# Gate and up of a SwiGLU layer as two-by-two block products, seven in place of eight

## The chip, the cores and the metric

One core of one Trainium2 chip runs the whole program. The metric is the device time of one execution in microseconds (us). TensorE multiplies matrices; VectorE, ScalarE and GpSimd work element by element; SyncE issues the transfers (DMA) between DRAM and SBUF. TensorE writes its sums into PSUM, eight banks of 512 fp32 values in each of 128 partitions. Each engine takes its own instructions in order and waits for others at semaphores.

## The reference

A trunk of two layers works on 1152 tokens (1024 of a prompt and 8 x 16 of running streams) of 1024 features. The first layer mixes by gated linear attention, the second by banded attention. Behind each mixer stands the feed-forward part, with 2816 inner features:

```
def _rmsnorm(x, g):
    y = x * lax.rsqrt(jnp.mean(x * x, axis=-1, keepdims=True) + EPS)
    return y * g

def _swiglu(h, wg, wu, wd):
    return (jax.nn.silu(h @ wg) * (h @ wu)) @ wd

for l in range(DEPTH):
    ...
    h = h + o
    h = h + _swiglu(_rmsnorm(h, norm_ffn[l]), ffn_w_gate[l], ffn_w_up[l], ffn_w_down[l])
```

All tensors are fp32. Only the feed-forward part is touched.

## The kernel before

The residual stream `S.res` lies in SBUF, features on partitions: 8 chunks of 128 features by 1152 tokens. The kernel is a row of phases with a barrier of all engines between them: load, input projection, linear attention ("gla", "go"), feed-forward `f0`, attention ("att", "ao"), feed-forward `f1`, store.

TensorE multiplies in the fp32r format, which holds fewer bits than fp32. So each operand is split into a rounded part (`hi`, a cast on ScalarE) and the rest (`lo`, a subtraction on GpSimd, some on VectorE), and `product` makes three matmuls of each pair of operands:

```
def product(pe, out, w_hi, w_lo, x_hi, x_lo, first, last):
    pe.matmul(out, w_hi, x_hi, start=first, stop=False)
    pe.matmul(out, w_lo, x_hi, start=False, stop=False)
    return pe.matmul(out, w_hi, x_lo, start=False, stop=last)
```

`ffn` begins with `Norm`: squares on ScalarE, their sums on VectorE, the sum over features and the spread of 1/rms over the partitions by small matmuls, then the normalised input in chunks of 384 tokens, each rounded and split into `S.x_hi` and `S.x_lo`. TensorE's first product waits for the first 8 chunks.

Then 11 trips, each over two tiles of 128 inner features. A tile of gate and up takes 3 groups of 384 tokens x 2 matrices x 8 chunks x 3 matmuls = 144 matmuls with 384 columns. ScalarE takes silu of gate (L715), VectorE multiplies by up (L806), ScalarE rounds (L719) and GpSimd splits (L744) the inner features, which stay in SBUF. Down of the two tiles follows in the same trip: 3 groups x 8 output chunks x 2 tiles x 3 = 144 matmuls, and VectorE adds each of the 24 sums to `S.res` (L813). A ring of six places takes the weights: SyncE fetches 512 KB units (L115), ScalarE rounds them (L132), GpSimd splits them (L137). In all a layer has 22 x 144 = 3168 matmuls for gate and up and 1584 for down.

The functions that the diff touches, and what calls them:

Of the kernel before, what the change touches and what calls it, by code (L numbers as in the profile page):

```python
# [20 lines left out]
P = 128  # L21
# [57 lines left out]
def f32(ap):  # L79
    return ap.bitcast(F32)  # L80
# [583 lines left out]
def ffn(nc, S, tag, gain, w_gate, w_up, w_down):  # L664

    HT, SL, ST, BANKS = 2, 6, 3, 4
    trips = D_FF // P // HT
    PAIRS_B = HT * NG
    DOWN_B = NG * DK
    with semaphores(nc) as sem:  # L670
        pair_filled = sem(f"{tag}_pair_filled")
        gated = sem(f"{tag}_gated")
        pair_drained = sem(f"{tag}_pair_drained")
        hid_rounded = sem(f"{tag}_hid_rounded")
        hid_split = sem(f"{tag}_hid_split")
        down_filled = sem(f"{tag}_down_filled")
        down_drained = sem(f"{tag}_down_drained")
        with ExitStack() as ctx:
            ring = weight_ring(nc, sem, ctx, tag, SL, ST)
            hid_hi = ctx.enter_context(nc.sbuf_tensor(f"{tag}_hid_hi", [P, HT, TOK], F32R))  # L680
            hid_lo = ctx.enter_context(nc.sbuf_tensor(f"{tag}_hid_lo", [P, HT, TOK], F32R))
            gate = ctx.enter_context(nc.sbuf_tensor(f"{tag}_gate", [P, 2, GRP], F32))
            hid = ctx.enter_context(nc.sbuf_tensor(f"{tag}_hid", [P, 2, GRP], F32))
            ps = ctx.enter_context(nc.psum_tensor(f"{tag}_pair_ps", [P, 2, 2, 512], F32))
            dps = ctx.enter_context(nc.psum_tensor(f"{tag}_down_ps", [P, BANKS, 512], F32))
            norm = Norm(nc, S, sem, ctx, f"{tag}_norm", gain, dps[:, 0, :], [dps[:, 1 + t, :GRP] for t in range(NG)])
            block = ctx.enter_context(nc.Block())
            columns = [w.rearrange("(k p) n -> p k n", p=P) for w in (w_gate, w_up)]

            @block.sync  # L690
            def _(sp):
                with sp.Fori(0, trips) as it:
                    for j in range(SL):
                        f = j // 2 if j < 2 * HT else j - 2 * HT
                        if j < 2 * HT:
                            src = columns[j % 2][:, :, bass.ds(it * (HT * P) + f * P, P)]
                        else:
                            src = w_down[bass.ds(it * (HT * P) + f * P, P), :]
                        fetch_unit(sp, ring, it * SL + j, j, src)

            @block.scalar
            def _(act):
                def gate_up(it, f):
                    for j in (2 * f, 2 * f + 1):

                        act.wait_ge(pair_filled, it * PAIRS_B + (f + 1) * NG)
                        round_unit(act, ring, it * SL + j, j, it * (SL // ST) + j // ST)

                def hidden(it):
                    for g in range(PAIRS_B):  # L710
                        f, t = divmod(g, NG)
                        act.wait_ge(pair_filled, it * PAIRS_B + (PAIRS_B + g + 1))

                        act.wait_ge(pair_drained, it * PAIRS_B + (g + 1))
                        act.activation(gate[:, g % 2, :], ps[:, g % 2, 0, :GRP], ACT.Silu).then_inc(gated, 1)  # L715
                        act.wait_ge(pair_drained, it * PAIRS_B + (g + 3))

                        act.wait_ge(down_filled, it * DOWN_B + (t + 1) * DK)
                        act.copy(hid_hi[:, f, t * GRP:(t + 1) * GRP], hid[:, g % 2, :]).then_inc(hid_rounded, 1)  # L719
                        if g == 0:  # L720
                            for j in range(2 * HT, SL):

                                act.wait_ge(down_filled, it * DOWN_B + DOWN_B)
                                round_unit(act, ring, it * SL + j, j, it * (SL // ST) + j // ST)

                norm.scalar(act)
                gate_up(0, 0)
                norm.round(act)
                for f in range(1, HT):
                    gate_up(0, f)  # L730
                hidden(0)
                with act.Fori(1, trips) as it:
                    for f in range(HT):
                        gate_up(it, f)
                    hidden(it)

            @block.gpsimd
            def _(pool):
                def hidden(it):
                    for g in range(PAIRS_B):  # L740
                        f, t = divmod(g, NG)
                        pool.wait_ge(hid_rounded, it * PAIRS_B + (g + 1))
                        cols = slice(t * GRP, (t + 1) * GRP)
                        pool.tensor_tensor(hid_lo[:, f, cols], hid[:, g % 2, :], f32(hid_hi[:, f, cols]),  # L744
                                           ALU.subtract).then_inc(hid_split, 1)
                        if g == 0:
                            for j in range(2 * HT, SL):
# [1446 lines left out]
```

## Time and profile before

| | |
|---|---|
| median of 3 runs | 3267.63 us (3267.23 to 3272.99) |
| the profiled execution | 3271.86 us, span 3270.2 us |
| TensorE matmul busy | 3016.9 us (92%), 18260 matmuls |
| VectorE, ScalarE, GpSimd busy | 945.4, 789.1, 772.1 us |
| mean granted TensorE clock | 0.948 |
| DMA | 222.10 MB, mean 68 GB/s |

The span runs from the first to the last instruction. The granted clock is a share of 2.4 GHz; 0.50 is 1.2 GHz. Matmuls are pipelined, so the duration of one is a latency, and what one costs is the distance to the start of the next.

### The profile page before, as it was taken

How to read it: one execution, taken by the hardware profiler on the slowest of the kernel's cores; microseconds unless marked ns; L12 is line 12 of the kernel's file. 1: busy time of each engine (PE TensorE's matmuls, PEld its weight loads, DVE VectorE, ACT ScalarE, POOL GpSimd, SP SyncE). 2: the span in 40 equal slices, each digit the busy share in tenths (PEclk: the TensorE clock that was granted, in tenths of full speed). 3: DMA queues.
4: the chain of work that ended last, by engine and by line, in shares of the span. 5: the costliest groups of instructions: out<-in, count | busy, mean ns of one | idle time of the engine just before them, and what ended most of it. 6: DMA issues, size and time to landing. Idle time of an engine off the chain costs nothing. (4 is left out here: it accounts for less than half of the span.)

```text
span 3270.2 us, 46111 instructions
## 1 busy us (share of the span) xinstructions
PE 3016.9 (92%) x18260; PEld 2863.1 (88%) x18260; DVE 945.4 (29%) x1895; ACT 789.1 (24%) x1431; POOL 772.1 (24%) x513
## 2 busy tenths in 40 slices
PE   6999788797999999999889999984979999999997
PEld 6999667697999999999778787863979999999996
DVE  5111244414222222222523433342142222222224
ACT  3100153304111111111333434343041111111112
POOL 1212022304322223222221212101042322222220
PEclk8999777898999999999989999997989999999998
DMA  8423222302111111110312334335021111111101
GB/s 146 125 86 91 81 101 83 97 0 59 50 53 38 38 38 51 39 38 19 123 42 86 114 111 129 87 107 199 0 58 39 52 51 38 38 38 51 38 19 58
DMA packets 255539, 222.10 MB, mean 68 GB/s; under 512 B 20528, under 2 KB 236672, under 8 KB 254928
## 3 DMA queue, kind: packets, MB, share of 16 engines
q1 hardware_dynamic: 250560, 211.32, 22.2%
q10 hardware_dynamic: 4880, 9.44, 0.8%
q8 instruction: 64, 1.05, 0.1%
q14 instruction: 35, 0.29, 0.0%
HBM read 176.08 MB, written 60.37 MB: 72 GB/s over the span
## 5 line engine op out<-in xcount | busy, mean ns | idle before, releaser
L143 PE MATMUL f_pair_ps<-f_x_hi,f_w_hi 128*128 128x384 f32 x2112 | 708.3, 335 | 13.3 <-POOL f_x_lo L367 13.3
L145 PE MATMUL f_pair_ps<-f_x_lo,f_w_hi 128*128 128x384 f32 x2112 | 707.9, 335 | 0.0
L144 PE MATMUL f_pair_ps<-f_x_hi,f_w_lo 128*128 128x384 f32 x2112 | 707.9, 335 | 0.0
L143 PEld LDWEIGHTS f_pair_ps<-f_x_hi,f_w_hi 128*128 128x128 f32 x2112 | 398.3, 189 | 15.0 <-issue 15.0
L744 POOL TENSOR_TENSOR f_hid_lo<-f_hid,f_hid_hi 128x384 fp32r<-128x384 f32 x132 | 133.9, 1015 | 1142.0 <-ACT f_hid_hi L719 1142.0
L144 PEld LDWEIGHTS f_pair_ps<-f_x_hi,f_w_lo 128*128 128x128 f32 x2112 | 398.3, 189 | 0.0
L145 PEld LDWEIGHTS f_pair_ps<-f_x_lo,f_w_hi 128*128 128x128 f32 x2112 | 398.1, 188 | 0.0
L806 DVE TENSOR_TENSOR f_hid<-f_gate,f_pair_ps 128x384 f32<-128x384 f32 x132 | 73.2, 554 | 1020.8 <-ACT f_gate L715 1020.8
L813 DVE TENSOR_TENSOR res<-res,f_down_ps 128x384 f32<-128x384 f32 x528 | 292.6, 554 | 245.9 <-PE f_down_ps L145 245.9
L145 PE MATMUL f_down_ps<-f_hid_lo,f_w_hi 128*128 128x384 f32 x1056 | 353.0, 334 | 0.0
L143 PE MATMUL f_down_ps<-f_hid_hi,f_w_hi 128*128 128x384 f32 x1056 | 353.0, 334 | 0.0
L144 PE MATMUL f_down_ps<-f_hid_hi,f_w_lo 128*128 128x384 f32 x1056 | 353.0, 334 | 0.0
L137 POOL TENSOR_TENSOR f_w_lo<-f_stage,f_w_hi 128x1024 fp32r<-128x1024 f32 x132 | 314.6, 2404 | 133.0 <-ACT f_w_hi L132 132.3
L715 ACT ACTIVATE f_gate<-f_pair_ps 128x384 f32<-128x384 f32 x132 | 65.0, 492 | 1147.6 <-PE f_pair_ps L145 1147.6
L143 PE MATMUL in_ps<-in_x_hi,in_w_hi 128*128 128x384 f32 x600 | 203.7, 339 | 18.9 <-POOL in_w_lo L137 17.4
L144 PE MATMUL in_ps<-in_x_hi,in_w_lo 128*128 128x384 f32 x600 | 203.2, 339 | 0.0
L145 PE MATMUL in_ps<-in_x_lo,in_w_hi 128*128 128x384 f32 x600 | 202.8, 338 | 0.0
L143 PEld LDWEIGHTS f_down_ps<-f_hid_hi,f_w_hi 128*128 128x128 f32 x1056 | 198.3, 188 | 0.0
L144 PEld LDWEIGHTS f_down_ps<-f_hid_hi,f_w_lo 128*128 128x128 f32 x1056 | 198.3, 188 | 0.0
L145 PEld LDWEIGHTS f_down_ps<-f_hid_lo,f_w_hi 128*128 128x128 f32 x1056 | 198.3, 188 | 0.0
L132 ACT CAST f_w_hi<-f_stage 128x1024 fp32r<-128x1024 f32 x132 | 132.3, 1049 | 91.8 <-DMA f_stage<-in_ffn_w_up 88.3
L143 PEld LDWEIGHTS in_ps<-in_x_hi,in_w_hi 128*128 128x128 f32 x600 | 114.6, 191 | 20.1 <-POOL in_w_lo L137 11.1
(241 smaller groups left out, 4448.1 us busy)
## 6 DMA issues: line engine op xcount, KB each, us to landing
f_stage<-in_ffn_w_gate SPq DMA_DIRECT2D x44, 512.0 KB, 3.8
f_stage<-in_ffn_w_up SPq DMA_DIRECT2D x44, 512.0 KB, 3.8
f_stage<-in_ffn_w_down SPq DMA_DIRECT2D x44, 512.0 KB, 3.3
gla_rows<-in_sums SPq DMA_DIRECT2D x24, 576.0 KB, 3.2
in_stage<-in_gla_w_in SPq DMA_DIRECT2D x25, 512.0 KB, 4.5
att_w_stage<-in_w_kv SPq DMA_DIRECT2D x16, 512.0 KB, 5.0
att_k_cache<-in_cache_k SPq DMA_DIRECT2D x64, 128.0 KB, 2.4
att_v_cache<-in_cache_v SPq DMA_DIRECT2D x64, 128.0 KB, 3.9
```

The source lines that it names most:

```text
L132: act.copy(r.hi[:, j % r.slots, :], r.stage[:, j % r.stages, :]).then_inc(r.rounded, 1)
L137: pool.tensor_tensor(r.lo[:, j % r.slots, :], r.stage[:, j % r.stages, :], f32(r.hi[:, j % r.slots, :]), ALU.subtract).then_inc(r.split, 1)
L143: pe.matmul(out, w_hi, x_hi, start=first, stop=False)
L144: pe.matmul(out, w_lo, x_hi, start=False, stop=False)
L145: return pe.matmul(out, w_hi, x_lo, start=False, stop=last)
L715: act.activation(gate[:, g % 2, :], ps[:, g % 2, 0, :GRP], ACT.Silu).then_inc(gated, 1)
L744: pool.tensor_tensor(hid_lo[:, f, cols], hid[:, g % 2, :], f32(hid_hi[:, f, cols]), ALU.subtract).then_inc(hid_split, 1)
L806: dve.tensor_tensor(hid[:, g % 2, :], gate[:, g % 2, :], ps[:, g % 2, 1, :GRP], ALU.mult).then_inc(pair_drained, 1)
L813: dve.tensor_tensor(h, h, dps[:, g % BANKS, :GRP], ALU.add).then_inc(down_drained, 1)
```

## The change

The weights of one tile of gate and up, taken together, are a matrix of two by two blocks: rows gate and up, columns the first and the second four chunks of the 1024 features. The input is a matrix of two by two blocks as well: rows the two halves of the features, columns two groups of 288 tokens. There are two such sets of tokens, b = 0 and b = 1, 576 tokens each. The four block sums of the result take eight block products in the plain way. The change makes them of seven products of sums of blocks: `s1` to `s4` are sums of weight blocks, `t1` to `t4` sums of input blocks, and the results are put together from the products by the seven adds of `MADE` and `PARTS`. A block product is 4 chunks x 3 matmuls with 288 columns. So a tile takes 7 x 2 x 12 = 168 matmuls with 288 columns.

The input blocks and sums are made once a layer, at its start, in the order of `tokens(b)`. `schedule` runs the first and the last tile set after set, and the 20 in between with the sets taking turns. PSUM banks go round by eight (`BANKS`), and `bank_free` holds TensorE until the bank's last user is done.

`S.res` is written to DRAM at the start, and its place then holds weights and sums; it comes back piece by piece (`fetch_res`) at the start of down. The inner features go to DRAM (`hid_rows`) tile by tile and come back for down, which now follows all 22 tiles of gate and up, in four runs of 4, 6, 6 and 6 tiles; within a run a unit is one output chunk, with 3 sums in PSUM. Down keeps its 1584 matmuls with 384 columns, and VectorE's adds to `S.res` fall from 264 to 96 a layer. The loops are written out in place of `Fori`.

The diff, cut to its core:

```diff
 def ffn(nc, S, tag, gain, w_gate, w_up, w_down):
...
+    NB = 288
+    FT = D_FF // P
+    KH = DK // 2
...
+    RUNS = [range(0, 4), range(4, 10), range(10, 16), range(16, 22)]
+    HS = 14
+    UNITS = [(c, m) for c in range(len(RUNS)) for m in range(DK)]
...
+    ORDER = (1, 5, 6, 2, 7, 3, 4)
+    A_ORDER = ("a11", "s1", "s2", "a12", "s3", "s4", "a22")
...
+    def schedule(i):
+        if i in (0, LAST):
+            return [(n, b) for b in range(2) for n in range(7)]
+        return [(n, b) for n in range(7) for b in range(2)]
...
+    SEQ = [(i, n, b) for i in range(FT) for n, b in schedule(i)] + [(u, t) for u in range(len(UNITS)) for t in range(NG)]
+    DONE = {x: count + 1 for count, x in enumerate(SEQ)}
+    BANKS = [0, 1, 2, 3, 4, 5, 0, 2, 3, 6, 7, 4, 5, 0] + [q % 8 for q in range(14, len(SEQ))]
+    EARLIER = {x: max((o for o in range(q) if BANKS[o] == BANKS[q]), default=None) for q, x in enumerate(SEQ)}
...
+    MADE = ("u", "v", "c11", "w", "c22", "c12", "c21")
+    FINAL = {5: "c22", 6: "u", 2: "c11", 7: "w", 3: "c12", 4: "c21"}
...
+            def gu_free(engine, i, n):
+                o = 7 * i + n - R
+                if o >= 0:
+                    engine.wait_ge(product_done, passed(o // 7, o % 7))
+                elif gu_slot(i, n) >= R_OUT:
+                    res_free(engine)
+            def res_free(engine):
+                engine.wait_ge(x_made, STEPS[1, "b21"])
+                engine.wait_ge(spilled, 16)
...
+                def fetch_pair(i):
+                    if i >= 2:
+                        sp.wait_ge(w_split, 7 * (i - 1))
+                    elif i == 1:
+                        res_free(sp)
+                    for u in range(2):
+                        sp.dma_start(raw[i % 2][:, u, :].rearrange("p (k n) -> p k n", n=P),
+                                     columns[u][:, :, i * P:(i + 1) * P]).then_inc(raw_in[i % 2], 16)
...
+                def fetch_down(u):
+                    c, m = UNITS[u]
+                    sp.wait_ge(w_split, 7 * (FT - 1) if u < 2 else 7 * FT + u - 1)
...
+                fetch_pair(0)
+                sp.dma_start(S.res_rows, S.res[:]).then_inc(spilled, 16)
+                for i in range(FT):
+                    if i < LAST:
+                        fetch_pair(i + 1)
+                    else:
+                        for u in range(2):
+                            fetch_down(u)
+                    if i:
+                        for b in range(2):
+                            store_hidden(i - 1, b)
+                for k in RUNS[0]:
+                    fetch_hidden(k)
+                store_hidden(LAST, 0)
+                sp.wait_ge(w_split, 7 * FT)
+                for m in (0, 1, 4, 5):
+                    fetch_res(m)
+                sp.wait_ge(product_done, max(end_of_place(slot) for slot in range(R_OUT, R)))
+                for m in (2, 3):
+                    fetch_res(m)
+                store_hidden(LAST, 1)
+                for b in range(2):
+                    sp.wait_ge(stored[b], 16 * FT)
+                for m in (6, 7):
+                    fetch_res(m)
+                for u in range(2, len(UNITS) + 2):
+                    c, m = UNITS[u - 2]
+                    if c + 1 < len(RUNS) and m < len(RUNS[c + 1]):
+                        fetch_hidden(RUNS[c + 1][m])
+                    if u < len(UNITS):
...
+                def split_weight(i, n):
+                    name = A_ORDER[n]
+                    pool.wait_ge(w_rounded, 7 * i + n + 1)
+                    after = {"s1": "s2", "s2": "s4"}.get(name)
+                    if after:
+                        pool.wait_ge(w_summed if i else first_sums, 4 * max(i - 1, 0) + SUMS.index(after) + 1)
+                    pool.tensor_tensor(gu_weight(1, i, n), gu_sum(i, n) if name in SUMS else gu_raw(i, name),
+                                       f32(gu_weight(0, i, n)), ALU.subtract).then_inc(w_split, 1)
...
+                def split_x(b, o):
+                    pool.wait_ge(x_rounded, ROUNDS[b, o])
+                    after = {"t1": "t2", "t2": "t4"}.get(o)
+                    if after:
+                        pool.wait_ge(x_made, STEPS[b, after])
+                    pool.tensor_tensor(x_place(1, b, o), x_place(2, b, o), f32(x_place(0, b, o)),
+                                       ALU.subtract).then_inc(x_low, 1)
...
+                for u in range(1, len(UNITS) + 1):
+                    c, m = UNITS[u - 1]
+                    if u < len(UNITS):
+                        split_down(u)
+                    if c + 1 < len(RUNS) and m < len(RUNS[c + 1]):
+                        split_hidden(RUNS[c + 1][m])
...
+                def bank_free(x):
+                    if EARLIER[x] is None:
+                        return
+                    old = SEQ[EARLIER[x]]
+                    if len(old) == 2:
+                        pe.wait_ge(added, NG * old[0] + old[1] + 1)
+                    elif ORDER[old[1]] == 1:
+                        pe.wait_ge(p1_kept[old[2]], old[0] + 1)
+                    else:
...
+                for i in range(FT):
+                    for n, b in schedule(i):
+                        o = B_ORDER[n]
+                        if b == 0:
+                            pe.wait_ge(w_split, 7 * i + n + 1)
+                        if i == 0 and o in BY_DVE:
+                            pe.wait_ge(x_made, STEPS[b, f"low {o}"])
+                        if i == 0 and o not in BY_DVE:
+                            pe.wait_ge(x_low, LOWS[b, o])
+                        bank_free((i, n, b))
...
+                for u, (c, m) in enumerate(UNITS):
+                    pe.wait_ge(w_split, 7 * FT + u + 1)
+                    if m == 0:
+                        pe.wait_ge(hid_split, RUNS[c][-1] + 1)
+                    for t in range(NG):
...
+                def keep_p1(i, b):
+                    act.wait_ge(product_done, DONE[i, 0, b])
+                    if i:
+                        act.wait_ge(hid_done[b], 2 * i)
+                    act.copy(sets[b][:, P1, :], bank(i, 0, b)).then_inc(p1_kept[b], 1)
...
+                for n in range(7):
+                    round_weight(0, n)
+                act.wait_ge(summed_ps, KH)
+                act.activation(rms[:], sums_ps, ACT.Sqrt, bias=S.eps[:], scale=1.0 / D).then_inc(rooted, 1)
+                for b in range(2):
+                    for o in B_ORDER[:2]:
+                        round_x(b, o)
+                    if b:
+                        res_free(act)
+                    keep_p1(0, b)
+                    for o in B_ORDER[2:]:
+                        round_x(b, o)
+                ahead(0, 0, 1)
+                for h in range(2):
+                    gate(0, 0, h)
+                ahead(0, 2, 3, 4)
...
+                for i in range(1, LAST):
+                    for b in range(2):
+                        keep_p1(i, b)
+                    ahead(i, 0, 1, 2)
+                    for b in range(2):
+                        gate(i, b, 0)
+                    ahead(i, 3, 4)
+                    for b in range(2):
+                        gate(i, b, 1)
+                    ahead(i, 5, 6)
...
+                def low(b, o, after):
+                    dve.wait_ge(x_rounded, ROUNDS[b, o])
+                    dve.wait_ge(x_made, STEPS[b, after])
+                    dve.tensor_tensor(x_place(1, b, o), x_place(2, b, o), f32(x_place(0, b, o)),
+                                      ALU.subtract).then_inc(x_made, 1)
...
+                def tokens(b):
+                    normalise(b, "b11", 0, b)
+                    normalise(b, "b12", 0, 2 + b)
+                    difference(b, "t1", "t3", "b11", "b12")
+                    low(b, "b11", "t1")
+                    if b:
+                        for name in ("u", "v", "c11"):
+                            add(0, 0, name)
+                    normalise(b, "b22", 1, 2 + b)
+                    normalise(b, "b21", 1, b)
+                    difference(b, "t2", "b22", "t1", "b22")
+                    difference(b, "t4", "b21", "t2", "t2")
+                    low(b, "b21", "t4")
+                    if b:
+                        for name in ("w", "c22", "c12", "c21"):
+                            add(0, 0, name)
+                    difference(b, "t3", "b22", "t3")
+                    low(b, "b22", "t3")
+                    low(b, "t4", "t4")
...
+                PARTS = {"u": (6, P1, U), "v": (5, U, GATE + 1), "c11": (2, P1, GATE), "w": (7, U, W), "c22": (5, W, P1),
+                         "c12": (3, GATE + 1, GATE + 1), "c21": (4, W, U)}
+                def add(i, b, name):
+                    product_, old, new = PARTS[name]
+                    n = ORDER.index(product_)
+                    dve.wait_ge(product_done, DONE[i, n, b])
+                    if name == "u":
+                        dve.wait_ge(p1_kept[b], i + 1)
+                        if i:
+                            dve.wait_ge(stored[b], 16 * i)
+                    before = {"v": "u", "w": "v", "c22": "w", "c12": "v", "c21": "w"}.get(name)
+                    if before:
+                        dve.wait_ge(made[b], 7 * i + MADE.index(before) + 1)
...
+                def hidden(i, b, h):
+                    dve.wait_ge(silu[b], 2 * i + h + 1)
+                    dve.wait_ge(made[b], 7 * i + MADE.index("c22" if h else "c21") + 1)
+                    g = sets[b][:, GATE + h, :]
...
+                for i in range(1, LAST):
+                    ahead(i, "s1", "s2")
+                    for name in ("u", "v", "c11"):
+                        for b in range(2):
+                            add(i, b, name)
+                    ahead(i, "s3")
+                    for name in ("w", "c22"):
+                        for b in range(2):
+                            add(i, b, name)
+                    ahead(i, "s4")
+                    for name in ("c12", "c21"):
+                        for b in range(2):
+                            add(i, b, name)
+                    for h in (1, 0):
+                        for b in range(2):
+                            hidden(i, b, h)
...
+        S.hid_rows = dram("hid_rows", [D_FF // P, P, TOK])
...
-        with ExitStack() as phase:
-            operands(nc, S, phase, "f0")
-            ffn(nc, S, "f0", G_FFN0, a["ffn_w_gate"][0], a["ffn_w_up"][0], a["ffn_w_down"][0])
+        ffn(nc, S, "f0", G_FFN0, a["ffn_w_gate"][0], a["ffn_w_up"][0], a["ffn_w_down"][0])
...
```

## Rows read from the trace of the kernel before

**Rows 1.** By stretch: length, busy PE PEld DVE ACT POOL, clock, DMA, GB/s.

```profile
733.90:762.40 28.50, 8.89 (x24) 5.74 (x24) 23.48 (x40) 18.11 (x26) 10.87 (x7) 0.53 0.33 93
762.40:1588.30 825.90, 825.80 (x4752) 825.51 (x4752) 192.97 (x350) 137.62 (x212) 230.08 (x140) 1.00 0.13 39
2402.10:3229.00 826.90, 826.75 (x4752) 826.46 (x4752) 193.06 (x350) 137.71 (x212) 230.10 (x140) 1.00 0.13 39
```

**Rows 2.** Time line of TensorE in f0, first and last of 57: start, us.

```profile
780.00 0.34 PE L143 MATMUL f_pair_ps<-f_x_hi,f_w_hi 128*128 128x384 f32 x1
...
789.71 0.34 PE L145 MATMUL f_pair_ps<-f_x_lo,f_w_hi 128*128 128x384 f32 x1
```

**Rows 3.** Time line of TensorE in the attention, first and last of 24.

```profile
1902.04 0.28 PE L143 MATMUL att_sums_ps<-att_wv_hi,att_x_hi 128*128 128x256 f32 x1
...
1904.79 0.28 PE L145 MATMUL att_sums_ps<-att_wv_lo,att_x_hi 128*128 128x256 f32 x1
```

**Rows 4.** Time line, f0's end and start: VectorE behind TensorE, TensorE behind VectorE.

```profile
1587.91 0.34 PE L145 MATMUL f_down_ps<-f_hid_lo,f_w_hi 128*128 128x384 f32 x1
1588.28 0.56 DVE L813 TENSOR_TENSOR res<-res,f_down_ps 128x384 f32<-128x384 f32 x1 [0.49 <-PE f_down_ps L145]
...
739.69 0.56 DVE L336 TENSOR_TENSOR f_norm_acc<-f_norm_acc,f_norm_work 128x384 f32<-128x384 f32 x1
740.17 0.55 DVE L331 TENSOR_TENSOR f_norm_acc<-f_norm_work 128x384 f32<-128x384 f32 x1
...
740.31 0.37 PE L313 MATMUL f_down_ps<-ones,f_norm_acc 128*128 128x1 f32 x1 [6.43 <-DVE f_norm_acc L336]
```

**Rows 5.** Time line of TensorE, its first products in f0.

```profile
762.45 0.66 PE L143 MATMUL f_pair_ps<-f_x_hi,f_w_hi 128*128 128x384 f32 x1 [6.39 <-POOL f_x_lo L367]
762.90 0.52 PE L144 MATMUL f_pair_ps<-f_x_hi,f_w_lo 128*128 128x384 f32 x1
763.22 0.52 PE L145 MATMUL f_pair_ps<-f_x_lo,f_w_hi 128*128 128x384 f32 x1
```

**Rows 6.** Groups by line and shape: busy us, mean ns of one, idle before.

```profile
L813 DVE TENSOR_TENSOR res<-res,f_down_ps 128x384 f32<-128x384 f32 x528 | 292.6, 554 | 245.9 <-PE f_down_ps L145 245.9
L1291 DVE TENSOR_TENSOR mix_least<-mix_least,mix_soft 128x1152 f32<-128x1152 f32 x4 | 5.4, 1357 | 11.7 <-ACT mix_soft L1153 11.7
L132 ACT CAST f_w_hi<-f_stage 128x1024 fp32r<-128x1024 f32 x132 | 132.3, 1049 | 91.8 <-DMA f_stage<-in_ffn_w_up 88.3 <-DMA f_stage<-in_ffn_w_down 3.5
...
L137 POOL TENSOR_TENSOR f_w_lo<-f_stage,f_w_hi 128x1024 fp32r<-128x1024 f32 x132 | 314.6, 2404 | 133.0 <-ACT f_w_hi L132 132.3
L744 POOL TENSOR_TENSOR f_hid_lo<-f_hid,f_hid_hi 128x384 fp32r<-128x384 f32 x132 | 133.9, 1015 | 1142.0 <-ACT f_hid_hi L719 1142.0
```

**Rows 7.** The normalising in f0 (time line), and splits of its result (ns min/median/max).

```profile
754.28 1.65 DVE L360 SCALAR_TENSOR_TENSOR f_norm_work<-res,gains,f_down_ps 128x384 f32<-128x384 f32 x3
...
L367 POOL TENSOR_TENSOR f_x_lo<-f_norm_work,f_x_hi x30: 993/1250/1347, 756.5 to 2412.8; 128x384 fp32r<-128x384 f32 x30
L367 DVE TENSOR_TENSOR f_x_lo<-f_norm_work,f_x_hi x18: 545/750/1167, 755.9 to 2412.1; 128x384 fp32r<-128x384 f32 x18
```

**Rows 8.** DMA issues: count, KB each, median us to landing.

```profile
gla_rows<-in_sums SPq DMA_DIRECT2D x24, 576.0 KB, 3.2
...
res_rows<-res SPq DMA_DIRECT2D x1, 4608.0 KB, 17.1
```

**Rows 9.** Attention: a wait, two stretches, TensorE's waits in the second (total, times, longest).

```profile
1862.63 0.66 PE L1833 MATMUL att_turn_ps<-ident,att_probs 128*128 128x128 f32 x2 [2.16 <-ACT att_o L1968]
...
1862.20:1865.70 3.50, 3.06 (x15) 3.10 (x16) 0.42 (x1) 2.40 (x7) 2.38 (x1) 0.51 0.09 25
1986.00:2213.00 227.00, 211.04 (x1693) 170.76 (x1692) 92.89 (x273) 100.55 (x271) 26.49 (x31) 1.00 0.36 108
...
PE att_turn_ps L1833 <- ACT att_p_turned L1960: 5.1, 5, 1.1
PE att_turn_ps L1833 <- ACT att_o L1968: 4.0, 2, 2.3
```

More of the change, by code:

```diff
@@ L726, in _ @@
[L726 to L747, printed above, removed]
-                                split_unit(pool, ring, it * SL + j, j)
-                pool.sem_inc(ring.split, ST)
-                for j in range(2):
-                    split_unit(pool, ring, j, j)
-                norm.gpsimd(pool)
-                for j in range(2, 2 * HT):
-                    split_unit(pool, ring, j, j)
-                hidden(0)
-                with pool.Fori(1, trips) as it:
-                    for j in range(2 * HT):
-                        split_unit(pool, ring, it * SL + j, j)
-                    hidden(it)
@@ new lines, in _ @@
+                ahead(0, 0, 1)
+                for h in range(2):
+                    gate(0, 0, h)
+                ahead(0, 2, 3, 4)
+                for h in range(2):
+                    gate(0, 1, h)
+                ahead(0, 5, 6)
+                for i in range(1, LAST):
[8 more added lines that the diff above has]
+                    ahead(i, 5, 6)
@@ new lines, in _ @@
+                keep_p1(LAST, 0)
+                round_down(0)
+                gate(LAST, 0, 0)
+                for k in RUNS[0][:2]:
+                    round_hidden(k)
+                gate(LAST, 0, 1)
+                keep_p1(LAST, 1)
+                for k in RUNS[0][2:]:
+                    round_hidden(k)
+                for h in range(2):
+                    gate(LAST, 1, h)
+                for u in range(1, len(UNITS) + 1):
+                    c, m = UNITS[u - 1]
+                    if u < len(UNITS):
+                        round_down(u)
+                    if c + 1 < len(RUNS) and m < len(RUNS[c + 1]):
+                        round_hidden(RUNS[c + 1][m])
@@ new lines, in _ @@
+                PARTS = {"u": (6, P1, U), "v": (5, U, GATE + 1), "c11": (2, P1, GATE), "w": (7, U, W), "c22": (5, W, P1),
[11 more added lines that the diff above has]
+                        dve.wait_ge(made[b], 7 * i + MADE.index(before) + 1)
+                    dve.tensor_tensor(sets[b][:, new, :], bank(i, n, b), sets[b][:, old, :], ALU.add).then_inc(made[b], 1)
@@ new lines, in _ @@
+                for b in range(2):
+                    for name in MADE:
+                        add(LAST, b, name)
+                    for h in (1, 0):
+                        hidden(LAST, b, h)
+                for u, (c, m) in enumerate(UNITS):
+                    if c == 0:
+                        dve.wait_ge(res_in[m], 16)
+                    for t in range(NG):
+                        dve.wait_ge(product_done, DONE[u, t])
+                        h = S.res[:, m, t * GRP:(t + 1) * GRP]
+                        dve.tensor_tensor(h, h, bank(u, t), ALU.add).then_inc(added, 1)
```

339 lines of the change are left out of this document (244 added, 95 removed).

## The prediction

> **What bounds the kernel now.** The profile was read from coarse to fine. First the busy time by stretch [rows 1]: the two feed-forward stretches (f0 and f1) hold 1652.8 of the 3270.2 us, and in them TensorE is busy 825.80 of 825.90 us at a clock of 1.00, which is 2.4 GHz, while VectorE, ScalarE and GpSimd are busy for 17 to 28%. In front of each lie 28.5 us of norm in which TensorE is nearly idle. So inside these stretches only TensorE's own issue counts, and a new wait of TensorE costs all of its length. Then the time line, for what one matmul takes. The rows give 0.33 us, but that is a latency, for they overlap: the 57 starts from 780.00 to 789.71 lie 9.71/56 = 173.4 ns apart [rows 2]. In the attention 24 starts of 256 columns lie 2.75/23 = 119.6 ns apart [rows 3]. The difference is 53.8 ns for 128 columns, 0.42 ns a column, with 12 to 13 ns fixed.
>
> **Term 1, the matmuls.** Gate and up took 22 x 144 = 3168 matmuls of 384 columns a layer, 3168 x 173.4 = 549.3 us. Now it is 22 x 7 products x 2 halves x 12 = 3696 of 288 columns. Between the two rows, 288 columns cost 119.6 + 32 x 0.42 = 133.1 ns, so 491.9 us: **-57.4 us a layer**. Seven eighths of the columns give 10.4%, because the fixed part is paid more often. Down keeps its 1584 matmuls of 384 columns, 274.7 us. The bounds are narrow (proportional to columns 130, by the fixed part of the longer row 133.4).
>
> **Term 2, a wait at the eleventh product of a pair.** A product is now 12 x 133.1 = 1.60 us, a pair of tiles 14 products, 22.4 us. The banks go round by eight, so the eleventh product (block 5, half 0) writes the bank of the third (ORDER 5, half 0). That bank is free only after "c22", for FINAL[5] is "c22", and "c22" can only follow "w", which needs the ninth product. VectorE's order is w half 0, w half 1, c22 half 0, c22 half 1, and w half 1 waits for the tenth product. So the bank that TensorE wants directly after the tenth product comes free two VectorE operations after its end. From rows: VectorE starts 0.37 us after the start of the last 384-column matmul, next to its latency of 0.34; 96 columns fewer make it 0.33. Its next operation starts 0.48 later for 384 elements, so 0.38 for 288. An add of 554 ns at 384 elements is 454 at 288 (554 and 1357 for 384 and 1152 give 1.05 ns an element). TensorE goes on 0.06 after VectorE's end (739.69 + 0.56 to 740.31) [rows 4, 6]. Sum 0.33 + 0.38 + 0.45 + 0.06 = 1.22 us after the start of the last matmul, where the next would have started after 0.13. The first matmul after a wait costs some more: 0.45 in place of 0.32 at half clock [rows 5], so about 0.07 here. That is 1.15 us in each of the 20 pairs in between (the first and the last run half after half, where c22 is long done): **+23 us a layer**. Bounds: 0.9 (18 us) where the adds overlap more, 1.4 (28 us).
>
> The other waits of a pair are covered. The copy of block 1 ends 4 us into a pair and its bank is wanted at 12.8. ScalarE has 7 roundings of 512, about 0.6 each, and 6 short operations, some 7 us; GpSimd 7 splits of 1.29, 9.1 us; VectorE 18 operations of 288 and 4 sums of 512, 10.9 us [rows 6]; a pair lasts 23.5. The tightest is GpSimd's queue: the split of s2 waits for s4, made behind c22 some 18 us into the pair before, and five splits stand behind it, to about 2 us into the pair. TensorE wants the first of these 6.4 us in. Without that cover each would cost its 1.3 us. Fetches and stores of a pair, 1024 and 576 KB, are 6 us at the 4608 KB in 17.1 us of the spill [rows 8].
>
> **Term 3, the first pair.** The matrices are now made from the normalised input in passes, and the first pair uses each as it comes. The statistics are cut differently (seven roundings of weights ahead of the root, nine small multiplies for three larger ones); I see no large shift to either side and leave the start of the normalising at 754.3 [rows 7], with 3 us open both ways. Per half VectorE then has 16 normalisings of 288 elements, about 0.45 us each (three of 384 took 1.65), and 8 passes of 1152 elements at 1.36 [rows 6], 18 us; the roundings of 1152, about 1.2 us each, that it waits for add about 4, and the second half has 7 adds more. Both halves end near 802 if VectorE and GpSimd never hinder each other. They do: with both inputs in SBUF the split took VectorE 545 ns at least, 750 at the median and 1167 at most, GpSimd 993 to 1347 [rows 7]. GpSimd's splits are now 2.68 us long (1.02 for 384 elements and 2.40 for 1024 in the rows before), three a half, 16 us in all; the waits for ScalarE cover about half of that, so with full turns the halves end near 810. TensorE has one product left then, so the pair ends at 804 to 812. Before, as many columns would have ended at 762.45 + 2.0 (slow clock at the start) + 22.4 = 786.8. **+21 us a layer**, the middle of 17 and 25; bounds 12 and 30, with the 3 us of the start and a clock that may stay at half longer.
>
> The Trainium skill (SBUF — State Buffer, Who interferes with whom) says that a VectorE instruction with two SBUF inputs contends with a GpSimd one that reads SBUF, and calls the shared ports an exclusive lock. By a full lock this term would be 25, by none 17; the row's median lies between.
>
> **Term 4, the start of down.** SyncE's queue is in order: the store of the last pair's second half, a wait for its landing, two pieces of the residual, hidden tile 4, then weights of unit 2. After the last product of the pair the adds and the gate take 1.6 us and the store 3.2 (a 576 KB row); then 576 + 576 + 576 + 256 KB at 269 KB a us are 7.4. Rounding (1.2), GpSimd's split of the hidden tile (2.68) and of the weights (1.29), which stand in that order, and about 1 us of issue bring it to 18 us [rows 6, 8]. TensorE has two units of 36 matmuls, 12.5 us, to bridge it: **+6 us a layer**, bounds 0 (transfers overlap) and 10. After that GpSimd needs 4.5 us a unit of 6.2 or 9.4 us, and the round trip through DRAM is hidden.
>
> **Sum.** -57.4 + 23 + 21 + 6 = -7.4 us a layer, -15 for two: 3271.9 of the profiled execution becomes 3257. The median of the runs is 3267.6, 4 us less; on that scale it is **3253 us**.
>
> **Rivals.** (a) *The wait of term 2 doesn't show*, since the adds come early enough: -46, so 3207. For it: TensorE never waits in the old stretch although its banks go round there too [rows 1]. Against it: the order of the adds leaves no slack, by the rows.
> (b) *The first pair takes far longer*: VectorE and GpSimd take turns in full and TensorE, with gaps of 5 to 7 us, stays at 1.2 GHz. Then it is +35 a layer in place of 21: 3281. For it: the clock was 0.53 in the norm before [rows 1], with such gaps. It decides against the change from +28.
> (c) *The clock falls at each new wait.* In the attention a wait of 2.16 us was followed by a stretch at 0.51 of 3.5 us; but in another of 227 us the clock was 1.00 with a wait of 2.3 [rows 9]. At half clock 288 columns cost 240 ns, so 3.5 us lose 1.5; 40 times that is 60: 3313, slower. It decides from a quarter of the waits on. Waits of 1.15 us speak against it; 1.1 was among those of the second stretch.
> The Trainium skill (TensorE: Matmul & The Clock Gate, A second HAM failure mode: psum-queue depth-cycling) tells of small idle times between groups of matmuls that cycle through PSUM banks and make the clock swing. The rows show one fall and one that stayed away.
> (d) *The change doesn't do what it says*: 288 columns still cost 173 ns because the load of the weights, not the columns, sets the pace: 3696 x 0.1734 = 640.9, +149 a layer in place of term 1, 3551. The 119.6 ns of the 256-column rows exclude it nearly.
>
> **How the numbers follow.** Forecast 0.58 (own range 3236 to 3272, from the bounds of terms 2 to 4 that are not all at one end), (a) 0.12, (b) 0.18, (c) 0.08, (d) 0.02, something that saves more 0.02. All low bounds give -57.4 + 18 + 12 + 0 = -27.4 a layer, 3213; all high ones -57.4 + 28 + 30 + 10 = +10.6, 3289. 3216 to 3289 leaves out most of (a), and (c) and (d), some 2 in 10. 0.2% is 6.5 us, about what a measurement of this kernel can tell from no change. The forecast gives faster 0.42, the same 0.13, slower 0.03; (a) and the last are faster, 0.14; (b) lies at the upper edge, 0.03 the same and 0.15 slower; (c) and (d) are slower: 0.56, 0.16, 0.28.
>
> **What would show it.** In f0 after: 288-column starts 133 ns apart (term 1); in 20 pairs a wait of TensorE for a VectorE add, 1.1 to 1.2 us and nowhere else (term 2); the first pair ending some 70 us after ScalarE's first square at 735.4 (term 3); one wait at the third down unit for GpSimd's split (term 4); clock 1.00 from the second pair on. Wrong would make it: waits for weights inside pairs, a clock below 1.00 there, or no wait at the eleventh product.

## The result: slower by 0.4%

Over fifteen runs each, the median rose from 3270.78 us (3267.23 to 3278.66) to **3284.32 us** (3276.31 to 3294.76): ratio **1.0042**, 95% interval 1.003 to 1.0053. The forecast was 3253 and faster. The time lies inside the range given, on the other side of no change. The profiled execution of after took 3282.21 us, span 3280.5, where before's were 3271.9 and 3270.2.

The starts of ScalarE's first square and of TensorE's last matmul of each feed-forward layer split the two spans:

| us | f0 | between f0 and f1 | f1 | behind f1 |
|---|---|---|---|---|
| before | 852.54 | 787.19 | 853.49 | 41.57 |
| after | 859.72 | 785.23 | 859.32 | 40.85 |

So each layer became 5.8 to 7.2 us *longer*, where 7.4 less had been forecast; the rest, whose instructions the change leaves as they were, took 2.7 less. (The stretch between the layers differs by up to 7 us among the kernels of this document, so its 2.0 need not be a gain of the change.) The stretches of f0 in after, which answer to [rows 1] (length, busy time of PE, PEld, DVE, ACT and POOL, clock, DMA share, GB/s):

```profile
733.90:765.90 32.00, 19.73 (x80) 18.00 (x81) 16.87 (x26) 15.94 (x15) 15.67 (x11) 0.62 0.47 181
765.90:816.60 50.70, 30.71 (x168) 28.25 (x168) 43.77 (x49) 16.30 (x17) 23.13 (x8) 0.77 0.16 42
816.60:1289.40 472.80, 452.59 (x3360) 448.49 (x3361) 214.50 (x446) 128.47 (x270) 185.04 (x146) 1.00 0.24 69
1289.40:1311.80 22.40, 22.40 (x170) 22.40 (x169) 11.63 (x20) 7.87 (x12) 13.44 (x6) 1.00 0.64 225
1311.80:1345.60 33.80, 27.52 (x146) 27.20 (x145) 7.99 (x14) 9.90 (x12) 20.02 (x11) 0.90 0.70 248
1345.60:1595.30 249.70, 249.70 (x1442) 249.48 (x1440) 46.58 (x84) 33.52 (x37) 80.46 (x39) 1.00 0.21 67
```

One row of before (825.80 of 825.90 us busy) has become five, and four places can be read off. The norm is 3.5 us longer. The first pair takes 50.7 us with VectorE busy for 43.8 of them and TensorE for 30.7. The twenty pairs in the middle have 20.2 us of TensorE idle at a clock of 1.00 throughout. The start of down has 6.3 us idle and a clock of 0.90. Only the last pair and the rest of down run as TensorE can.

**The wait at the eleventh product** (time line, a pair in the middle; start, length, engine, line, what ended the idle time before):

```profile
927.02 0.29 PE L144 MATMUL f_ps<-f_x_hi,f_w_lo 128*128 128x288 f32 x1
...
927.16 0.29 PE L145 MATMUL f_ps<-f_x_lo,f_w_hi 128*128 128x288 f32 x1
927.49 0.46 DVE L1183 TENSOR_TENSOR res<-f_ps,res 128x288 f32<-128x288 f32 x1 [1.14 <-PE f_ps L145]
927.86 0.45 DVE L1183 TENSOR_TENSOR f<-f_ps,f 128x288 f32<-128x288 f32 x1
928.23 0.45 DVE L1183 TENSOR_TENSOR res<-f_ps,res 128x288 f32<-128x288 f32 x1
...
928.46 0.37 PE L143 MATMUL f_ps<-f_x_hi,f_w_hi 128*128 128x288 f32 x1 [1.01 <-DVE f L1183]
...
928.66 0.29 PE L144 MATMUL f_ps<-f_x_hi,f_w_lo 128*128 128x288 f32 x1
```

Read down: the tenth product's last matmul starts at 927.16; VectorE starts w half 1 0.33 later, c22 half 0 0.37 after that, whose end (927.86 + 0.45 = 928.31) lets TensorE go on at 928.46. From start to start it is 1.30 us where 0.13 is the rule, and the next one is 0.07 late as well: 1.24 us lost. The list of TensorE's waits (total us, times, longest) has these 40 in its first row, together with one of 4.1 us in each first pair. The other rows are those that f has in its matrix products. Before had only two such waits there, for the split of the first input, 13.3 us together.

```profile
PE f_ps L143 <- DVE f L1183: 48.4, 42, 4.1
...
PE f_ps L143 <- POOL f_x_lo L919: 30.8, 12, 7.1
...
PE f_ps L143 <- POOL f_w_lo L911: 11.8, 2, 6.3
...
PE f_ps L143 <- DVE f_x_lo L1121: 7.3, 2, 3.7
```

**The first pair** (time line of VectorE; the rows that answer to [rows 7]):

```profile
755.03 4.13 DVE L1201 TENSOR_SCALAR f_squares<-ident,f_rms 128x128 f32<-128x128 f32 x9
759.41 3.49 DVE L1109 SCALAR_TENSOR_TENSOR f_x_whole<-res,gains,f_ps 128x288 f32<-128x288 f32 x8 [0.25 <-PE f_ps L977]
762.93 1.36 DVE L1116 TENSOR_TENSOR f_x_whole<-f_x_whole 128x1152 f32<-128x1152 f32 x1
...
772.69 2.81 DVE L1121 TENSOR_TENSOR f_x_lo<-f_x_whole,f_x_hi 128x1152 fp32r<-128x1152 f32 x1 [0.88 <-ACT f_x_hi L1038]
775.43 3.79 DVE L1116 TENSOR_TENSOR f_x_whole<-f_x_whole 128x1152 f32<-128x1152 f32 x1
781.50 4.13 DVE L1121 TENSOR_TENSOR f_x_lo<-f_x_whole,f_x_hi 128x1152 fp32r<-128x1152 f32 x2 [2.28 <-ACT f_x_hi L1038]
...
808.92 5.22 DVE L1121 TENSOR_TENSOR f_x_lo<-f_x_whole,f_x_hi 128x1152 fp32r<-128x1152 f32 x2 [2.28 <-ACT f_x_hi L1038]
```

GpSimd over the same time (time line):

```profile
770.87 7.13 POOL L919 TENSOR_TENSOR f_x_lo<-f_x_whole,f_x_hi 128x1152 fp32r<-128x1152 f32 x2 [12.97 <-DVE f_x_whole L1116]
780.48 2.65 POOL L919 TENSOR_TENSOR f_x_lo<-f_x_whole,f_x_hi 128x1152 fp32r<-128x1152 f32 x1 [2.48 <-ACT f_x_hi L1038]
```

The same pass of 1152 elements lasts 1.36 us at 762.93 and 2.81 or 3.79 where the two splits of GpSimd run beside it, which take 7.13 us together. The third split of GpSimd, which starts 1.0 us before VectorE's next pass, takes 2.65, and that pass (the first of the two at 781.50) takes 2.86. VectorE's chain of the first pair is 54.7 us long, from 759.41 to the end of the last pass at 814.14, and the second pair starts at 816.68.

**The statistics** in front of it (time line of TensorE):

```profile
738.91 15.52 PE L972 MATMUL f_ps<-ones,f_squares 128*128 128x1 f32 x72 [5.06 <-DVE f_squares L1196]
758.04 4.21 PE L977 MATMUL f_ps<-f_squares,ones 128*128 128x288 f32 x8 [3.60 <-DVE f_squares L1201]
```

Before, there were three groups like this one, the last of them, 18 records in all:

```profile
748.68 1.44 PE L313 MATMUL f_down_ps<-ones,f_norm_acc 128*128 128x1 f32 x6 [2.74 <-DVE f_norm_acc L336]
```

There the last sums ended at 750.12. Now the squares are summed by 36 products of one column (72 records, two a product), which take TensorE 15.52 us; the root cannot come before 754.43, and nine multiplies (4.13 us) and the products that spread the roots stand between it and the normalising at 759.41.

**The start of down** (time line of TensorE; SyncE's queue over the same time behind it):

```profile
1324.13 0.34 PE L145 MATMUL f_ps<-f_x_lo,f_w_hi 128*128 128x384 f32 x1
1330.76 0.69 PE L143 MATMUL f_ps<-f_x_hi,f_w_hi 128*128 128x384 f32 x1 [6.29 <-POOL f_w_lo L911]
1331.24 0.52 PE L144 MATMUL f_ps<-f_x_hi,f_w_lo 128*128 128x384 f32 x1
...
1335.40 0.48 PE L145 MATMUL f_ps<-f_x_lo,f_w_hi 128*128 128x384 f32 x1
1335.72 0.34 PE L143 MATMUL f_ps<-f_x_hi,f_w_hi 128*128 128x384 f32 x1
```

```profile
1313.95 0.52 SPq L849 DMA_DIRECT2D hid_rows<-res  x1
1318.85 0.80 SPq L863 DMA_DIRECT2D res<-res_rows  x2
1319.76 0.37 SPq L860 DMA_DIRECT2D f_x_whole<-hid_rows  x1
1320.17 0.50 SPq L844 DMA_DIRECT2D f_raw<-in_ffn_w_down  x1
```

The chain is the one that the prediction wrote down: store, wait for its landing, two pieces of the residual, hidden tile, weights. The wait is 6.6 us from start to start. Behind it some fifteen matmuls start 0.32 us apart in place of 0.17: the clock stood at 1.2 GHz (granted clock 0.50) until 1335.7.

### The profile page after: what moved, and what is told of

Its sections match the earlier page's. It is cut to its first block and busy times, and to the rows that moved or that the text cites. A ratio compares the mean times of both kernels' runs of the same rounds, so it can differ in the third digit from the quotient of the medians.

```text
span 3280.5 us, 48505 instructions
## 1 busy us (share of the span) xinstructions
PE 2949.5 (90%) x19428; PEld 2782.4 (85%) x19428; DVE 1196.2 (36%) x2395; ACT 900.7 (27%) x1679; POOL 968.4 (30%) x655
## 5 line engine op out<-in xcount | busy, mean ns | idle before, releaser
L143 PE MATMUL f_ps<-f_x_hi,f_w_hi 128*128 128x288 f32 (+1 forms) x2976 | 933.3, 314 | 90.5 <-DVE f L1183 40.4
L144 PE MATMUL f_ps<-f_x_hi,f_w_lo 128*128 128x288 f32 (+1 forms) x2976 | 927.1, 312 | 0.0
L145 PE MATMUL f_ps<-f_x_lo,f_w_hi 128*128 128x288 f32 (+1 forms) x2976 | 925.6, 311 | 0.0
L143 PEld LDWEIGHTS f_ps<-f_x_hi,f_w_hi 128*128 128x128 f32 x2976 | 564.9, 190 | 103.7 <-issue 63.4
L145 PEld LDWEIGHTS f_ps<-f_x_lo,f_w_hi 128*128 128x128 f32 x2976 | 566.4, 190 | 0.0
L144 PEld LDWEIGHTS f_ps<-f_x_hi,f_w_lo 128*128 128x128 f32 x2976 | 565.6, 190 | 0.0
L906 POOL TENSOR_TENSOR f_w_lo<-f_w_whole,f_w_hi 128x512 fp32r<-128x512 f32 x136 | 176.4, 1299 | 347.7 <-DVE f_w_whole L1165 228.8
L1183 DVE TENSOR_TENSOR f<-f_ps,f 128x288 f32<-128x288 f32 x308 | 139.6, 455 | 294.2 <-PE f_ps L145 290.3
L143 PE MATMUL f_ps<-f_x_hi,spare 128*128 128x288 f32 x544 | 161.7, 297 | 9.3 <-DVE f L1183 8.1
L144 PE MATMUL f_ps<-f_x_hi,spare 128*128 128x288 f32 x544 | 160.6, 295 | 0.0
L145 PE MATMUL f_ps<-f_x_lo,spare 128*128 128x288 f32 x544 | 160.2, 294 | 0.0
```

The source lines that it names most:

```text
L906: pool.tensor_tensor(gu_weight(1, i, n), gu_sum(i, n) if name in SUMS else gu_raw(i, name), f32(gu_weight(0, i, n)), ALU.subtract).then_in ...
L1183: dve.tensor_tensor(sets[b][:, new, :], bank(i, n, b), sets[b][:, old, :], ALU.add).then_inc(made[b], 1)
```

## The experiments

The theory after this reading: each layer's gain of the matmuls (56.3 us) is eaten by three waits that are independent of each other: VectorE's order of adds (some 24 us a layer), VectorE and GpSimd taking turns in the first pair together with a late start of it, and SyncE's order at the start of down. The rivals were that the wait at the eleventh product would move to another operand once its adds came early, that the first pair's length is the sheer amount of VectorE's work, so that handing VectorE *more* of it would make it longer, and that the waits cover for each other and don't add.

**Adds half by half.** One loop is turned inside out, so that w and c22 of half 0 are made before TensorE's tenth product ends:

```diff
-                    for name in ("w", "c22"):
-                        for b in range(2):
+                    for b in range(2):
+                        for name in ("w", "c22"):
```

> VectorE does w and c22 of half 0 ahead of w and c22 of half 1, nothing else is changed. Theory 1 (the eleventh product of the 40 middle pairs waits for the order of the adds): the gap of 1.30 us in each pair goes away, a pair lasts 22.4 in place of 23.63 us, some 50 us less: 3234 us, ratio to the kernel before 0.989. Theory 2 (seven products leave no room, and what is no longer waited for there is waited for at the next bank or at GpSimd's split of the weights): the waits get another name and the pair stays above 23 us, less than 20 us gained, ratio above 0.998.

Measured: 3236.26 us (3234.57 to 3238.11), ratio to before 0.9883 [0.9867, 0.99]. The stretch of the twenty pairs and one more:

```profile
817.30:1287.70 470.40, 470.40 (x3528) 470.40 (x3529) 245.60 (x466) 137.40 (x282) 200.82 (x151) 1.00 0.27 80
```

470.40 us for 3528 matmuls are 133.3 ns each, with TensorE busy all the time. f0 falls by 23.1 us and f1 by 25.5. The wait is gone and nothing took its place, so it was the order of two loops and not the amount of VectorE's work (245.6 of 470 us).

**Down fetched first.** SyncE issues two hidden tiles and the weights of one unit ahead of the last store, the weights of one more ahead of the wait for its landing, and the last two pieces of the residual behind them:

```diff
+                fetch_hidden(RUNS[1][0])
+                fetch_down(2)
+                fetch_hidden(RUNS[1][1])
                 store_hidden(LAST, 1)
+                fetch_down(3)
                 for b in range(2):
                     sp.wait_ge(stored[b], 16 * FT)
                 for m in (6, 7):
                     fetch_res(m)
-                for u in range(2, len(UNITS) + 2):
+                for u in range(4, len(UNITS) + 2):
```

> SyncE issues hidden tiles 4 and 5 and the weights of down unit 2 ahead of the last store of hidden features, and those of unit 3 ahead of the wait for its landing. Theory 1 (down's third unit is late because its fetch stands behind that wait, and the clock falls in the gap): the gap of 6.6 us and the half clock of the 16 or so matmuls behind it go away, 9 us a layer, 18 us in all: 3266 us, ratio 0.9985. Theory 2 (the transfers themselves or GpSimd's splits are too slow at the start of down): the wait stays at 3 us or more, less than 8 us gained, ratio above 1.0015.

Measured: 3270.75 us, ratio to before 0.9994 [0.9981, 1.0007], half a per cent under after. TensorE at the third unit of down in f0:

```profile
1324.14 0.34 PE L145 MATMUL f_ps<-f_x_lo,f_w_hi 128*128 128x384 f32 x1
1324.85 0.44 PE L143 MATMUL f_ps<-f_x_hi,f_w_hi 128*128 128x384 f32 x1 [0.38 <-POOL f_w_lo L915]
1325.13 0.34 PE L144 MATMUL f_ps<-f_x_hi,f_w_lo 128*128 128x384 f32 x1
1325.31 0.34 PE L145 MATMUL f_ps<-f_x_lo,f_w_hi 128*128 128x384 f32 x1
```

The wait is 0.7 us in place of 6.6, and the half clock that followed it is gone with it: after one more step of 0.28 the starts are 0.17 to 0.18 apart. f0 became 7.5 us shorter and f1 5.4 (there 1.8 us of wait and some half clock remained), 13 us where 18 had been expected.

**All splits of the input on VectorE.** GpSimd's three splits a half are given to VectorE, which already had the four others:

```diff
-    BY_DVE = ("b11", "b21", "b22", "t4")
+    BY_DVE = B_ORDER
...
+                    low(b, "t1", "t2")
                     difference(b, "t4", "b21", "t2", "t2")
+                    difference(b, "t3", "b22", "t3")
+                    low(b, "t2", "t4")
                     low(b, "b21", "t4")
...
-                    difference(b, "t3", "b22", "t3")
+                    low(b, "t3", "t3")
                     low(b, "b22", "t3")
```

> All seven splits of the input's sums are done by VectorE, none by GpSimd, which adds three passes of 1.36 us to each half of VectorE's chain. Theory 1 (VectorE and GpSimd take turns when both read two inputs from SBUF, and the first pair waits for it): no pass of VectorE lasts over 1.5 us, the first pair ends some 6 us sooner, 13 us in all: 3271 us, ratio 1.000. Theory 2 (VectorE's own work sets the first pair's pace): three passes more a half make it 8 us later a layer, 3300 us, ratio 1.009.

Measured: 3269.62 us, ratio to before 0.9992 [0.9982, 1.0001]. VectorE's two kinds of passes in the first pair of f0 (busy us, mean ns of one, idle before), first in after, then here:

```profile
L1121 DVE TENSOR_TENSOR f_x_lo<-f_x_whole,f_x_hi 128x1152 fp32r<-128x1152 f32 x8 | 17.7, 2229 | 6.5 <-ACT f_x_hi L1038 6.3
L1116 DVE TENSOR_TENSOR f_x_whole<-f_x_whole 128x1152 f32<-128x1152 f32 x7 | 12.7, 1816 | 0.1
```

```profile
L1122 DVE TENSOR_TENSOR f_x_lo<-f_x_whole,f_x_hi 128x1152 fp32r<-128x1152 f32 x14 | 19.3, 1419 | 0.4
L1117 DVE TENSOR_TENSOR f_x_whole<-f_x_whole 128x1152 f32<-128x1152 f32 x8 | 10.7, 1354 | 0.1
```

The chain's first and last rows (time line of VectorE):

```profile
762.14 3.49 DVE L1110 SCALAR_TENSOR_TENSOR f_x_whole<-res,gains,f_ps 128x288 f32<-128x288 f32 x8 [0.25 <-PE f_ps L978]
...
803.83 4.81 DVE L1122 TENSOR_TENSOR f_x_lo<-f_x_whole,f_x_hi 128x1152 fp32r<-128x1152 f32 x3
```

With six passes more VectorE is done *earlier*: its chain is 46.5 us (762.14 to 808.64) in place of 54.7, and the layers are 9.1 and 8.9 us shorter. One of its 14 splits costs 1.42 us on the mean where 2.23 was the mean of 8; one took 2.28, beside a split of weights by GpSimd, and none of the others over 1.36. In after the 15 passes of the two rows took 30.4 us, 10 more than at 1.36 each, and VectorE waited 6.3 for ScalarE's roundings; the six passes that GpSimd saved it are 8 us.

So the amount of work was not the limit. But the turns are only one of two parts. Over the chain VectorE's busy time fell from 47.9 to 45.8 us, the six more passes included, and its idle time from 6.9 to 0.7. The edit also makes the difference t3 earlier, ahead of the split of b21, and leaves VectorE splits to do while ScalarE rounds. What that order alone would give, with GpSimd keeping its splits, was not run.

**All three together.**

> The three edits together. Theory 1 of each: the gains add up, 50 + 18 + 13 = 81 us less, 3203 us, ratio 0.979. If the places interfere (a pair without its wait leaves too little cover for the splits of the weights), less than 60 us are gained, ratio above 0.986.

Measured: **3202.43 us** (3201.69 to 3205.87), ratio to before **0.9783** [0.9767, 0.9799]. Against after the three alone gave 1.59, 0.48 and 0.50 per cent of before's time, 2.57 in sum; together they give 2.59. Within the intervals the gains add up, so none of the waits was covering another. This version beats both kernels. Its f0 in four stretches:

```profile
733.90:767.17 33.27, 20.64 (x84) 18.04 (x83) 18.59 (x26) 16.04 (x15) 15.70 (x11) 0.59 0.45 174
767.17:809.95 42.78, 31.20 (x168) 29.78 (x169) 41.99 (x56) 16.59 (x18) 2.47 (x2) 0.76 0.19 50
809.95:1280.35 470.40, 470.40 (x3530) 470.40 (x3529) 245.77 (x466) 137.20 (x281) 201.30 (x151) 1.00 0.27 80
1280.35:1555.84 275.49, 274.70 (x1586) 274.38 (x1584) 54.57 (x98) 43.64 (x49) 100.68 (x49) 1.00 0.28 92
```

What is left of the change's price stands in the first two rows: VectorE is busy for 42.0 of 42.8 us, so the first pair is now bounded by VectorE's own work.

**The sums in one go.** On top of the three, VectorE adds all squared tiles and TensorE sums them with a matrix of ones, so that the 36 products, the nine multiplies and the spreading go. ScalarE's last three roundings of weights also move behind the roots. The core of the edit:

```diff
-                    for i in range(NT):
-                        m = pe.matmul(sums_ps[:, i:i + 1], pairs[:, c % 2, i * P:(i + 1) * P], S.ones[:, :1],
-                                      start=c + i == 0, stop=c + i == KH + NT - 2)
+                for t in (0, 2, 1, 3):
+                    pe.matmul(spread[t], S.ones[:], pairs[:, 0, t * NB:(t + 1) * NB]).then_inc(summed_ps, 1)
...
-                for i in (0, 1, 2, 4, 5, 6, 3, 7, 8):
-                    dve.tensor_scalar(diag[:, i * P:(i + 1) * P], S.ident[:], rms[:, i:i + 1], None,
-                                      ALU.mult).then_inc(diagonal, 1)
...
+                        dve.reciprocal(spread[t], x_place(2, 1, B_ORDER[6])[:, t, :]).then_inc(spread_out, 1)
```

> On top of the three edits of the run before (adds half by half, hidden tiles and weights of down fetched first, all splits on VectorE). VectorE now adds all eight squared tiles itself (seven adds of 1152 elements in place of four), TensorE sums them over the partitions in four 288-column products with a matrix of ones, which leaves the sums on every partition, ScalarE takes the root of them and VectorE the reciprocal into the same banks; the 36 products of one column, the nine multiplies and the four products that spread the roots are gone. Theory: the end of the statistics is set by the 36 products at 431 ns each (last one done near 755) and the nine multiplies (5.04 us), and the first pair is a chain of VectorE that starts with the first normalising. By the rows: the last square near 744.2, two adds of 1.36 more, a product of 1.1, a root and two reciprocals of about 0.4 each: normalising starts near 751 in place of 760.7, and the second pair as much earlier, 9 to 10 us a layer: about 3184 us, ratio to before about 0.973. Rival: the earlier passes run into GpSimd's four sums and seven splits of weights (743.9 to 759.7), take turns with them, and half of it is lost: about 3193 us, 0.976. If the start of the statistics did not matter: 3202, 0.978.

Measured: 3211.95 us (3210.76 to 3216.27), ratio to before 0.9824 [0.9808, 0.984], *slower* than the version that it stands on, by 0.4% of before's time (the two come from two rounds on two chips, each with its own runs of before). VectorE's time line in f0 says why nothing came of it inside the layer:

```profile
742.74 2.24 DVE L1202 TENSOR_TENSOR f_squares<-f_squares 128x1152 f32<-128x1152 f32 x1
...
749.69 2.30 DVE L1206 TENSOR_TENSOR f_squares<-f_squares 128x1152 f32<-128x1152 f32 x1
753.94 3.77 DVE L1211 RECIPROCAL f_ps<-f_x_whole 128x288 f32<-128x288 f32 x2 [1.95 <-ACT f_x_whole L1057]
757.62 3.41 DVE L1112 SCALAR_TENSOR_TENSOR f_x_whole<-res,gains,f_ps 128x288 f32<-128x288 f32 x8
...
778.82 3.77 DVE L1211 RECIPROCAL f_ps<-f_x_whole 128x288 f32<-128x288 f32 x2
```

The first normalising in the version that it stands on:

```profile
760.69 3.48 DVE L1114 SCALAR_TENSOR_TENSOR f_x_whole<-res,gains,f_ps 128x288 f32<-128x288 f32 x8
```

The adds take 2.24 to 2.30 us beside GpSimd's sums of weights in place of 1.36, and a reciprocal of 288 elements takes 1.89 us where 0.4 had been assumed. Normalising starts at 757.62 in place of 760.69 and the first product at 764.03 in place of 767.17, 0.34 of each because the layer itself began earlier; but the second pair of reciprocals stands in VectorE's chain and takes 3.77 back: the second pair of tiles starts at 810.38 against 809.95. f0 is 819.52 us against 819.78, f1 820.91 against 818.33. All three expectations missed. Another 6.8 us arose between the layers (791.92 against 785.11), where the two kernels have the same instructions. In the traces TensorE's clock stood at 1.2 GHz for 92.2 us of that stretch here and for 81.9 in the version that it stands on; half of the difference, some 5 us, is an estimate of what that cost. What brought the clock down more often is not settled. The stretch lay between 785.1 and 791.9 in all the kernels here, and the two longest, this one and that of the splits on VectorE (791.0), are the two with 92.2 us at 1.2 GHz.

## Why the prediction was wrong

Per layer, as forecast and as f0 of after shows it:

| term | forecast | measured | how measured |
|---|---|---|---|
| 1, matmuls | -57.4 | -56.3 | 22 pairs of 22.40 us for 22 of 24.96 |
| 2, eleventh product | +23 | +24.7 | 20 pairs in 472.74 us for 448.0 |
| 3, first pair | +21 | +29.9 | second pair starts at 816.68, for 786.8 |
| 4, start of down | +6 | +8.9 | first three units in 27.57 us for 18.72 |
| sum | -7.4 | +7.2 | last matmul starts at 1595.06 for 1587.91 |

**Term 1 held.** 133.3 ns a matmul against 133.1. Rival (d) is out.

**Term 2 held.** The chain is the one written down, add by add, and its 1.24 us stand against 1.15 forecast. The first experiment shows that it is the whole of the middle's loss. Rivals (a) and (c) are out: the wait does show, and 20 waits of 1.30 us in 472.8 us left the clock at 1.00. The Trainium skill (TensorE: Matmul & The Clock Gate, A second HAM failure mode: psum-queue depth-cycling) has a case in which micro-idling between groups of matmuls that cycle through PSUM banks makes the clock swing. Here the banks go round by eight with one idle time in each 23.6 us, and nothing swung, so that case is not this one.

**Term 3 is the step that failed**, by 8.9 of the 14.6 us that the sum was off. The mechanism was right and the size was not, in two places. The first is "leave the start of the normalising at 754.3". It came at 759.41, 5.1 later: the sums of squares had grown from 9 products of one column to 36, which ended only at 754.43 where they had ended at 750.12. They are part of the change, though not of the core of the diff shown ahead of the prediction; the prediction weighed the roundings and the multiplies and put these at nothing. The second is the choice of the middle between "never hinder each other" (17) and "full turns" (25). The passes lasted 2.1 to 3.8 us beside GpSimd's splits and 1.36 without, and the chain's 54.7 us are what full turns from 754.3 to 810 gave, 55.7. So 25 + 5 = 30. The third experiment shows the turns: with GpSimd's splits gone the passes last 1.36 again. What the late start cost is read from the chain of waits; no run shows it by itself, for the last one began normalising 2.7 us sooner (from ScalarE's first square) and spent that on its reciprocals.
The Trainium skill (SBUF — State Buffer, Who interferes with whom) says that a VectorE instruction with two SBUF inputs contends with a GpSimd one that reads SBUF, over ports that it calls an exclusive lock. The trace agrees: a pass of 1.36 us became 2.81 and 3.79 beside two splits of GpSimd, and these grew too, to 7.13 us for two where one that started ahead of VectorE's pass took 2.65. The prediction had that rule beside it and went by the median of [rows 7], which came from splits of 384 elements that met only part of the time (545 ns at the shortest, 1167 at the longest).
Rival (b) gave +35 by full turns and a clock at half throughout. The first half came true; the clock of that stretch was 0.77.

**Term 4** had the chain right and 6.6 us of wait for 6. What it lacked is what comes behind the wait: some fifteen matmuls at 0.32 us in place of 0.17, 2.3 us. The second experiment shows that with 0.7 us of wait in place of 6.6 they run at 0.17.

**The sum.** In after the profiled execution grew by 10.3 us: +7.2 and +5.8 in the layers, -2.0 between them and -0.7 behind. The median of the runs lay 2 us above the profiled execution, not 4 below it as assumed, which is 6 more of the 31 us by which the forecast missed. Of the bounds, all high ones gave +10.6 a layer; the outcome lay near that end, with terms 2 to 4 all above their chosen values and term 3 at its bound of 30. The forecast's own range had counted on these bounds not falling together.

## What to carry to other kernels

When fewer matmuls meet more element-wise work, price the first tile by itself: there the other engines' chain has no tile before it to hide in, and its start depends on every step of the statistics, the smallest products included. Where banks go round, look up which add frees the next one and put that add first; here the order of two nested loops was worth some 24 us a layer. Before giving work to GpSimd beside VectorE, add to its own time what it adds to VectorE's passes: here VectorE with all of the splits, in a slightly different order, was faster than the two together. And a shorter way to the start is no gain where it puts its work on the engine that bounds what follows, as the reciprocals of the last experiment did.

## What the runs showed of the hardware

- Behind a wait of TensorE of 6.6 us the matmuls ran at half clock (granted clock 0.50) for 5 us, and waits of 4 to 7 us in the first pair had such matmuls behind them too; twenty waits of 1.30 us, 23.6 us apart, left the clock at 1.00.
- A product of one column is far from free: 36 of them took 15.52 us, 0.43 each, where four of 288 columns of the same type took 4.21, 1.05 each (the two rows of the statistics), both at a granted clock of 0.50.
- VectorE's reciprocal of 288 elements took 1.89 us, 6.5 ns an element, where an add has 1.05 [rows 6]. The Trainium skill (VectorE: DVE Perf Modes, First, the fixed hardware budget) tells of a reciprocal that divides iteratively, with a repeat count of 8. It gives no rate, and no run here shows that this is what makes the six-fold price.
